# Background attention stages merged into one step per conv tile, and a fourth PSUM copy on ScalarE

## Chip, cores and metric

One Trainium2 chip, all 8 NeuronCores. Each core runs the same program on its own slice of the batch (one prompt of 2048 tokens, and 16 of the 128 sample sequences with 4 new tokens each); the cores exchange nothing. The metric is device time in microseconds (us) of the slowest core.

## What is computed

Two layers of a decoder with three parallel branches. Cut to what matters here:

```python
h = rmsnorm(x); z = h @ w_in                      # 11 slices of width 1024
u = cc * hc                                        # gated short conv
y = conv_w[0]*u[t-2] + conv_w[1]*u[t-1] + conv_w[2]*u[t]
conv_br = (bc * y * silu(gc)) @ w_br_conv
pool_br = (pooled(hp) * silu(gp)) @ w_br_pool      # windows 2, 4, 8, 16
s = q . mem_k / 16;  p = softmax(s);  o = p . mem_v
att_br  = (o * silu(ga)) @ w_br_att
x = x + (sig(mc)*conv_br + sig(mp)*pool_br + sig(ma)*att_br) @ w_out
```

The prompt computes its own `mem_k`, `mem_v` (256 entries). The sample sequences read theirs from a cache, `cache_mem_k` and `cache_mem_v`: per core and layer 16 sequences x 256 entries x 4 heads x 256 values, of each.

## The kernel before

The prompt is worked in two halves of 1024 tokens. Half 0 holds the tiles P0 and P1 (512 columns each) and S (the 64 sample columns); half 1 holds P2 and P3. For each half and each layer the phases follow one another: (half 0 only: the prompt's keys and values), norm, (half 0 only: `sample_pre_att`), `conv_phase`, `pool_phase`, `att_phase`, merge, out. Every engine runs its instructions in the order in which this Python code records them; a tracker adds the semaphore waits. So the recorded order is the schedule, and an instruction that waits holds up all that stands behind it on its engine.

Weights come in blocks of 512 KB (as bf16) through a ring of 7 slots, `wring`. Their DMAs, and those of the cache, are issued by GpSimd (POOL) on one queue; `ws_release(n)` issues the next n of them.

`conv_phase` takes blocks of channels J = 0 to 3, in each two chunks `jj`, in each the tiles of the half. One turn of the inner loop, an *iteration* here, is: 32 matmuls into four PSUM banks (hc, cc, bc, gc; 8 matmuls each), copies out of PSUM on ScalarE (ACT), the product `u` and the conv taps on VectorE (DVE), a halo copy `halo_out` of the last columns of `u` on POOL, and then `bg_drain`, which records some background steps. Half 0 has 24 iterations per layer, in the order P, P, S, P, P, S and so on; J ends behind iterations 5, 11, 17 and 23 (counted from 0), where `ws_release(4)` stands.

The background steps are the sample attention. There are 16 units u = 0 to 15 per layer (one head, four sequences). For each: `st_L(u)` loads 512 KB of K (`Kq`, read from `ck`) and 512 KB of V (`Vq`, from `cv`) into one of two buffers that lie in `mgR`; `st_T(u)` transposes K by 16 TensorE transposes into two banks, which are copied into `KTq` (one copy on ACT, one on DVE); `st_S(u)` makes the scores and ACT their exponential; `st_O(u)` makes the sums over V, and DVE copies them to `doS`; `st_E` closes a head. Before, `bg` holds 52 small steps in the order T0, S0, O0 with L2, T1, S1, O1 with L3, ...; two are taken per conv iteration, so 48 go in the conv phase and the last four in the pool phase.

Of the kernel before, what the change touches and what calls it, by code (L numbers as in the profile page):

```python
# [8 lines left out]
AF = mybir.ActivationFunctionType  # L9
ALU = mybir.AluOpType  # L10
# [190 lines left out]
def build_program():  # L201
# [30 lines left out]
    with es:  # L232
# [46 lines left out]
        def rB(b, lo=0, hi=512):  # L279
            return ("B%d" % b, lo * 4, hi * 4)  # L280
# [341 lines left out]
        def sample_pre_att(l):  # L622
            t = HALVES[0][2]
            n = t.n
            hrd = [rA("hT", kc, t.col, n) for kc in range(KC)]
            rhs = [hT[:, kc, t.col:t.col + n] for kc in range(KC)]
            for hh in range(4):
                rq, rga = ws_take("sq%d" % hh), ws_take("sga%d" % hh)
                for dc in range(2):
                    c = 2 * hh + dc  # L630
                    cs = slice(dc * 128, (dc + 1) * 128)
                    b = balloc()
                    mm(banks[b][:, 0:n], [(wring[:, rq, kc, cs], rhs[kc]) for kc in range(KC)],
                       hrd + [rW(rq)], [rB(b, 0, n)], name="mm_sq")
# [11 lines left out]
            def st_L(u):
                hh, qd, kb = u // 4, u % 4, u % 2
                ksrc = ck[l, 4 * qd:4 * qd + 4, :, hh, :].rearrange("b (m p) d -> p b m d", p=128)
                vsrc = cv[l, 4 * qd:4 * qd + 4, :, hh, :].rearrange("b (m p) d -> p b m d", p=128)
                dma("pool", Kq[kb], ksrc, "Kq%d" % kb, [], [R_KQ[kb]], name="ld_K")  # L650
                dma("pool", Vq[kb], vsrc, "Vq%d" % kb, [], [R_VQ[kb]], name="ld_V")

            def st_T(u):
                kb = u % 2
                for hb in range(2):
                    bb = balloc()
                    items_ = []
                    bv = banks[bb][:, :].bitcast(BF16)
                    for bl in range(2):
                        for dc in range(2):  # L660
                            for mc in range(2):
                                c0 = (bl * 2 + dc) * 256 + mc * 128
                                items_.append((bv[:, c0:c0 + 128], Kq[kb][:, 2 * hb + bl, mc, dc * 128:(dc + 1) * 128], identb[:, :]))
                    tr_multi(items_, [R_KQ[kb], "identb"], [rB(bb)], name="tr_K")
                    outv = KTq[:, 2 * hb:2 * hb + 2, :, :]
                    inv = bv[:, 0:1024].rearrange("p (b c m) -> p b c m", b=2, c=2)
                    evac(hb, outv, inv, [rB(bb)], rKTq(hb), name="ev_KT")
                    bfree(bb)

            def st_S(u):  # L670
# [13 lines left out]
            def st_O(u):  # L684
                hh, qd, kb = u // 4, u % 4, u % 2
                pq = pqS[:, kb, :]
                r_pq = rG("pqS", kb, 16)
                b = balloc()
                groups = []
                for bl in range(4):  # L690
                    groups.append((banks[b][:, bl:16:4],
                                   [(ones_1[:, :], pq[:, bl * 8 + mc * 4: bl * 8 + mc * 4 + 4]) for mc in range(2)]))
                mm_multi(groups, [r_pq, "ones_1"], [rB(b, 0, 16)], name="mm_dens")
                for dc in range(2):
                    groups = []
                    for bl in range(4):
                        groups.append((banks[b][:, 16 + dc * 16 + bl: 16 + (dc + 1) * 16:4],
                                       [(Vq[kb][:, bl, mc, dc * 128:(dc + 1) * 128], pq[:, bl * 8 + mc * 4: bl * 8 + mc * 4 + 4])
                                        for mc in range(2)]))
                    mm_multi(groups, [r_pq, R_VQ[kb]], [rB(b, 16 + dc * 16, 32 + dc * 16)], name="mm_os")  # L700
                outv = doS[:, hh, :, :].rearrange("p w (t b) -> p w t b", b=16)[:, :, :, 4 * qd:4 * qd + 4]
                inv = banks[b][:, 0:48].rearrange("p (w t b) -> p w t b", w=3, t=4)
                ew("dve", "copy", [rB(b, 0, 48)], [rG("doS", hh, 192)], out=outv, in_=inv, name="ev_do")
                bfree(b)

            def st_E(hh):
# [5 lines left out]
                    ew("dve", "tt", [rG("doS", hh, 192), rG("sgaS", c, 64)], [rA("aA", c, t.col, n)],  # L712
                       out=aA[:, c, t.col:t.col + n], in0=doS[:, hh, 1 + dc, :], in1=sgaS[:, c, :], op=ALU.mult, name="aA_s")

            st_L(0)
            st_L(1)
            for u in range(16):
                bg.append(lambda u=u: st_T(u))
                bg.append(lambda u=u: st_S(u))

                def o_and_l(u=u):
                    st_O(u)
                    if u + 2 < 16:
                        st_L(u + 2)
                bg.append(o_and_l)
                if u % 4 == 3:
                    bg.append(lambda hh=u // 4: st_E(hh))

        def conv_phase(l, half):
            tiles = HALVES[half]  # L730
# [8 lines left out]
            for J in range(4):  # L739
                rh, rc_, rb, rg = ws_take("hc%d" % J), ws_take("cc%d" % J), ws_take("bc%d" % J), ws_take("gc%d" % J)  # L740
                for jj in range(2):
                    j = 2 * J + jj
                    cs = slice(jj * 128, (jj + 1) * 128)
                    for t in tiles:
                        n, su = t.n, t.su
                        p = it % 2
                        it += 1
                        S_hc, S_u, S_sg, S_y, S_y2, S_bc = [6 * p + k for k in range(6)]
                        hrd = [rA("hT", kc, t.col, n) for kc in range(KC)]
                        rhs = [hT[:, kc, t.col:t.col + n] for kc in range(KC)]  # L750
                        b_h, b_c, b_b, b_g = balloc(), balloc(), balloc(), balloc()
# [11 lines left out]
                        else:  # L763
                            ew("pool", "copy", [rG("uH", l * 8 + j, 2)], [r_head], out=ue[:, 0:2], in_=uH[:, l, j, :], name="halo_in")
                        act(sview(S_hc, n), banks[b_h][:, 0:n], AF.Copy, [rB(b_h, 0, n)], [rS(S_hc, 0, n)], name="ev_hc")
                        ew("dve", "tt", [rB(b_c, 0, n), rS(S_hc, 0, n)], [r_body], out=ue[:, 2 * su:2 * su + n],
                           in0=banks[b_c][:, 0:n], in1=sview(S_hc, n), op=ALU.mult, name="u")
                        act(sview(S_bc, n), banks[b_b][:, 0:n], AF.Copy, [rB(b_b, 0, n)], [rS(S_bc, 0, n)], name="ev_bc")
                        act(sview(S_sg, n), banks[b_g][:, 0:n], AF.Silu, [rB(b_g, 0, n)], [rS(S_sg, 0, n)], name="silu_gc")
                        bfree(b_h, b_c, b_b, b_g)  # L770
                        if t.kind == "S":
                            ew("pool", "copy", [rS(S_u, n, n + 32)], [rG("cvSo", j, 32)], out=cvSo[:, j, :], in_=ue[:, n:n + 32], name="halo_out")
                        else:
                            ew("pool", "copy", [rS(S_u, n, n + 2)], [rG("uH", l * 8 + j, 2)], out=uH[:, l, j, :], in_=ue[:, n:n + 2], name="halo_out")
                        y = sview(S_y, n)
                        y2 = sview(S_y2, n)
                        ew("dve", "ts", [r_all, "vt"], [rS(S_y, 0, n)], out=y, in0=ue[:, 0:n], s1=vcol(V_CW, l * 24 + 0 * 8 + j),
                           s2=None, op0=ALU.mult, name="y0")
                        ew("dve", "stt", [r_all, "vt", rS(S_y, 0, n)], [rS(S_y2, 0, n)], out=y2, in0=ue[:, su:su + n],
                           scalar=vcol(V_CW, l * 24 + 1 * 8 + j), in1=y, op0=ALU.mult, op1=ALU.add, name="y1")  # L780
                        ew("dve", "stt", [r_all, "vt", rS(S_y2, 0, n)], [rS(S_y, 0, n)], out=y, in0=ue[:, 2 * su:2 * su + n],
                           scalar=vcol(V_CW, l * 24 + 2 * 8 + j), in1=y2, op0=ALU.mult, op1=ALU.add, name="y2")
                        ew("dve", "tt", [rS(S_bc, 0, n), rS(S_sg, 0, n)], [rS(S_y2, 0, n)], out=y2, in0=sview(S_bc, n), in1=sview(S_sg, n),
                           op=ALU.mult, name="bsg")
                        ew("dve", "tt", [rS(S_y2, 0, n), rS(S_y, 0, n)], [rA("aC", j, t.col, n)], out=aC[:, j, t.col:t.col + n],
                           in0=y, in1=y2, op=ALU.mult, name="aC")
                        bg_drain(2)
                ws_release(4)
            if half == 0:
                store_rows(lambda c: cvSo[:, c, :], 32, o_cvs[l], lambda c: rG("cvSo", c, 32), 10)  # L790
# [3 lines left out]
        def pool_phase(l, half):  # L794
# [102 lines left out]
            def stage_b(itm):  # L897
# [11 lines left out]
                    bfree(b)  # L909
                if itm["last"]:  # L910
                    ws_release(3)
                bg_drain(2)

            for k in range(len(items) + 1):
                if k < len(items):
# [289 lines left out]
```

How the kernel before makes its waits and increments, by code:

```python
    def emit(self, eng_name, eng, sems, dma_sems):  # L165
        waited = {}
        for o in self.streams[eng_name]:
            need = {}
            for p in o.deps:
                if p.dma_key is not None:
                    key, val, sem = ("d", p.dma_key), p.dma_val, dma_sems[p.dma_key]
                else:
                    key, val, sem = ("e", p.eng), p.val, sems[p.eng]
                if key not in need or need[key][0] < val:
                    need[key] = (val, sem)
            for key, (val, sem) in need.items():
                if waited.get(key, 0) >= val:
                    continue
                waited[key] = val
                eng.wait_ge(sem, val)
            ins = o.fn(eng)
            if o.dma_key is not None:
                ins.then_inc(dma_sems[o.dma_key], 16)
            elif o.inc:
                ins.then_inc(sems[o.eng], 1)
# [952 lines left out]
        @block.sync  # L1138
        def _(e):
            T.emit("sp", e, sems, dma_sems)
            for k in all_keys:
                e.wait_ge(dma_sems[k], 16 * T.dma_cnt[k])
```

## Time and profile before

| | before |
|---|---|
| runs | 2530.27 and 2704.44 us, median 2617.36 us |
| the profiled execution, its own time | 2541.16 us |
| its span, slowest of 8 cores (core 1) | 2539.4 us; the others 2507.6 to 2534.8 us |
| TensorE (PE) busy | 2142.3 us, 84% of the span |
| DVE / ACT / POOL busy | 1222.2 / 693.3 / 398.5 us |
| mean granted TensorE clock, core 1 | 0.916 |
| DMA, software queue (weights, K, V) | 178.28 MB |

The median shown lies between two runs that are 7% apart, so the profiled execution's own time, 2541 us, is what one execution is set against. In the trace, conv phase half 0 of layer 0 ends at 393 us (its iteration 3 starts at 184.8 us), that of layer 1 at 1106.6 us (iteration 3 at 898.4 us); conv phase of half 1, layer 0, runs from 1571.6 to 1684.8 us.

### The profile page before, as it was taken

Reading aid. Unit: us, or ns where it says so; the run is one execution under the profiler, and the core shown is the slowest. Engines: PE = TensorE matmul, PEld = TensorE weight load, DVE = VectorE, ACT = ScalarE, POOL = GpSimd, SP = SyncE. Lnnn points to the kernel's source line nnn. Section 1 sums busy time; section 2 is a strip of 40 time slices with the busy share of each in tenths; the row PEclk is TensorE's granted clock in tenths of the full one; section 3 lists DMA queues with packets and bytes.
Section 4 is the critical chain, followed back from the end, with each engine's and each line's share of the span. In section 5 each row is a group of like instructions: output and inputs, shape, how many; then the busy total and the mean of one; then the engine's idle time right before and its main releaser. Section 6 shows DMA issues by size and latency. Waiting matters only on the chain.

```text
span 2539.4 us, 36504 instructions; the slowest of 8 cores (2507.6 to 2539.4 us)
## 1 busy us (share of the span) xinstructions
PE 2142.3 (84%) x12808; PEld 1066.7 (42%) x12808; DVE 1222.2 (48%) x1938; ACT 693.3 (27%) x1260; POOL 398.5 (16%) x660
## 2 busy tenths in 40 slices
PE   3557869899996478688999966999999999999995
PEld 2424434444444235344444433444444444444443
DVE  1413436683333334347743345556833375765334
ACT  1313434331113134342311123223311222232112
POOL 1111212101111122222101100222011112300100
PEclk9768979999998688799999977999999999999997
DMA  8898966635567989756545633556366626645631
GB/s 147 107 121 90 117 77 91 91 50 67 67 92 108 118 100 111 91 88 87 67 51 68 81 76 95 67 72 88 50 74 77 83 34 82 85 60 67 76 50 66
DMA packets 370329, 208.95 MB, mean 82 GB/s; under 512 B 7684, under 2 KB 358020, under 8 KB 370120
## 3 DMA queue, kind: packets, MB, share of 16 engines
q0 software_dynamic: 353792, 178.28, 57.5%
q1 hardware_dynamic: 16360, 28.35, 3.7%
q8 instruction: 107, 1.75, 0.3%
q14 instruction: 70, 0.57, 0.1%
HBM read 371.08 MB, written 15.21 MB: 152 GB/s over the span
## 4 chain that ended last, share of the span: by engine, by line
PE 75%; DVE 9%; DMA 9%; ACT 4%; issue 3%; POOL 1%; DVEq 0%; SPq 0%; ACTq 0%; POOLq 0%
PE bank L331 71%; DMA wring<-w_in 3%; DMA mgR<-ck 3%; PE bank L353 3%; DVE scr L386 2%; ACT scr L364 2%; DVE scr L374 2%; DMA scr<-x_p 2%; ACT L364 1%; PE bank L343 1%; DVE hT L381 1%; DVE xT L381 1%; DVE scr L381 1%; DVE scr L384 1%; DVE aP L381 0%
## 5 line engine op out<-in xcount | busy, mean ns | idle before, releaser
L331 PE MATMUL bank<-hT,wring 128*128 128x512 bf16 (+1 forms) x7040 | 1381.0, 354 | 81.7 <-DMA wring<-w_in 55.4
L331 PEld LDWEIGHTS bank<-hT,wring 128*128 128x128 bf16 x7040 | 616.0, 101 | 784.2 <-issue 164.8
L364 ACT ACTIVATE scr<-bank 128x512 f32<-128x512 f32 (+5 forms) x930 | 494.1, 553 | 1496.0 <-PE bank L331 1279.3
L374 DVE TENSOR_TENSOR scr<-bank,scr 128x512 f32<-128x512 f32 x320 | 189.0, 596 | 593.8 <-ACT scr L364 418.1
L374 DVE TENSOR_TENSOR scr<-scr 128x512 f32<-128x512 f32 (+6 forms) x360 | 219.5, 610 | 218.7 <-ACT scr L364 171.8
L394 POOL DMA_DIRECT2D wring<-w_in x192 | 168.8, 886 | 883.7 <-PE bank L331 880.5
L364 ACT ACT_TABLE_LOAD x81 | 103.9, 1283 | 142.1 <-PE bank L331 88.7
L331 PE MATMUL bank<-aC,wring 128*128 128x512 bf16 (+1 forms) x640 | 131.4, 349 | 2.5 <-DVE aA L374 2.5
L331 PE MATMUL bank<-aA,wring 128*128 128x512 bf16 (+1 forms) x640 | 127.3, 342 | 0.0
L331 PE MATMUL bank<-aP,wring 128*128 128x512 bf16 (+1 forms) x640 | 127.3, 342 | 0.0
L381 DVE SCALAR_TENSOR_TENSOR scr<-scr,vt 128x512 f32<-128x512 f32 (+2 forms) x176 | 111.7, 641 | 18.0 <-DVE scr L381 0.6
L331 PE MATMUL bank<-mgR,wring 128*128 128x512 bf16 (+1 forms) x640 | 115.5, 342 | 2.8 <-DVE mgR L374 1.9
L386 DVE RECIPROCAL scr<-bank 128x512 f32<-128x512 f32 x32 | 107.2, 3349 | 0.0
L384 DVE COPY scr<-bank 128x256 f32<-128x256 f32 (+4 forms) x97 | 55.0, 576 | 105.6 <-PE bank L353 55.8
L381 DVE SCALAR_TENSOR_TENSOR scr<-scr 128x512 bf16<-128x512 f32 (+2 forms) x144 | 91.9, 638 | 12.1
L381 DVE SCALAR_TENSOR_TENSOR scr<-scr,bank 128x512 f32<-128x512 f32 x64 | 44.0, 687 | 102.9 <-ACT scr L364 102.9
L384 POOL COPY uH<-scr 128x2 f32<-128x2 f32 x64 | 24.0, 375 | 437.4 <-DVE scr L374 437.4
L331 PE MATMUL bank<-scr,ones_m 128*128 128x512 bf16 (+2 forms) x136 | 42.5, 482 | 56.6 <-ACT scr L364 34.8
L331 PE MATMUL bank<-scr,wring 128*128 128x256 bf16 (+2 forms) x288 | 57.2, 340 | 38.7 <-DVE scr L381 37.0
L353 PE MATMUL bank<-identf,scr 128*128 128x128 f32 (+2 forms) x216 | 45.7, 362 | 46.3 <-DMA scr<-x_p 39.4
L331 PEld LDWEIGHTS bank<-aC,wring 128*128 128x128 bf16 x640 | 56.0, 99 | 66.3 <-issue 7.6
L331 PEld LDWEIGHTS bank<-mgR,wring 128*128 128x128 bf16 x640 | 53.7, 98 | 64.2 <-issue 4.7
(79 smaller groups left out, 1338.9 us busy)
## 6 DMA issues: line engine op xcount, KB each, us to landing
wring<-w_in POOLq DMA_DIRECT2D x192, 512.0 KB, 7.8
mgR<-ck POOLq DMA_DIRECT2D x32, 512.0 KB, 7.7
mgR<-cv POOLq DMA_DIRECT2D x32, 512.0 KB, 8.0
wring<-w_kv POOLq DMA_DIRECT2D x16, 512.0 KB, 10.4
scr<-x_p SPq DMA_DIRECT2D x32, 256.0 KB, 4.7
wring<-w_bc POOLq DMA_DIRECT2D x16, 512.0 KB, 7.5
wring<-w_bp POOLq DMA_DIRECT2D x16, 512.0 KB, 8.4
wring<-w_ba POOLq DMA_DIRECT2D x16, 512.0 KB, 8.4
```

Source lines behind the costliest of these rows:

```text
L331: ins = pe.matmul(out_ap, l, r, start=(i == 0), stop=(i == n - 1))
L343: ins = pe.matmul(out_ap, l, r, start=(i == 0), stop=(i == n - 1))
L353: ins = pe.transpose(o, i, idn)
L364: return a.activation(out=out, in_=in_, func=func, **kw)
L374: return e.tensor_tensor(out=kw["out"], in0=kw["in0"], in1=kw["in1"], op=kw["op"])
L381: return e.scalar_tensor_tensor(out=kw["out"], in0=kw["in0"], scalar=kw["scalar"], in1=kw["in1"], op0=kw["op0"], op1=kw["op1"])
L384: return e.tensor_copy(kw["out"], kw["in_"])
L386: return e.reciprocal(kw["out"], kw["in_"])
L394: return q.dma_start(out=out, in_=in_)
```

## The change

1. **Order of the background steps.** `bg` now holds 18 steps, `macro(-1)` to `macro(16)`, one taken per conv iteration (the pool phase too takes one, of an empty list). `macro(k)` records S(k), then O(k-1), then the load L(k+1), then the end of a head where one is due, then T(k+1).
2. **First loads.** `st_L(0)` and `st_L(1)` are recorded ahead of the sample projections and no longer behind them.
3. **Copies moved.** Both copies of the transposed K, and the copy to `doS`, are on ACT and no longer on DVE.
4. **Conv.** `cc` too is copied out of PSUM by ACT (`ev_cc`); `u` reads that copy, and is recorded behind the four copies. The scratch tiles shrink from six to five per iteration: the conv taps write over the copies of hc and cc.

```diff
-                    evac(hb, outv, inv, [rB(bb)], rKTq(hb), name="ev_KT")
+                    evac(0, outv, inv, [rB(bb)], rKTq(hb), name="ev_KT")
...
-                ew("dve", "copy", [rB(b, 0, 48)], [rG("doS", hh, 192)], out=outv, in_=inv, name="ev_do")
+                act(outv, inv, AF.Copy, [rB(b, 0, 48)], [rG("doS", hh, 192)], name="ev_do")
...
-            st_L(0)
-            st_L(1)
-            for u in range(16):
-                bg.append(lambda u=u: st_T(u))
-                bg.append(lambda u=u: st_S(u))
...
+            def macro(k):
+                if 0 <= k < 16:
+                    st_S(k)
+                if 0 <= k - 1 < 16:
+                    st_O(k - 1)
+                    if k - 1 + 2 < 16:
+                        st_L(k - 1 + 2)
+                    if (k - 1) % 4 == 3:
+                        st_E((k - 1) // 4)
+                if k + 1 < 16:
+                    st_T(k + 1)
+            for k in range(-1, 17):
+                bg.append(lambda k=k: macro(k))
...
-                        ew("dve", "tt", [rB(b_c, 0, n), rS(S_hc, 0, n)], [r_body], out=ue[:, 2 * su:2 * su + n],
-                           in0=banks[b_c][:, 0:n], in1=sview(S_hc, n), op=ALU.mult, name="u")
+                        act(sview(S_cc, n), banks[b_c][:, 0:n], AF.Copy, [rB(b_c, 0, n)], [rS(S_cc, 0, n)], name="ev_cc")
...
+                        ew("dve", "tt", [rS(S_cc, 0, n), rS(S_hc, 0, n)], [r_body], out=ue[:, 2 * su:2 * su + n],
+                           in0=sview(S_cc, n), in1=sview(S_hc, n), op=ALU.mult, name="u")
...
-                        bg_drain(2)
+                        bg_drain(1)
```

On PE, from conv iteration 1 of layer 0 on, before. The matmuls on `hT,wring` with 512 or 64 columns are conv iterations of a P or an S tile; `bank<-identb,mgR` is T, `bank<-qsbS,scr` is S, and the two on `pqS` together are O.

```order
L331 MATMUL bank<-hT,wring 128x512 x32
L343 MATMUL bank<-pqS,ones 128x4 x8
L343 MATMUL bank<-pqS,mgR 128x4 x16
L353 MATMUL bank<-identb,mgR 128x128 x16
L331 MATMUL bank<-hT,wring 128x64 x32
L343 MATMUL bank<-qsbS,scr 128x4 x16
L343 MATMUL bank<-pqS,ones 128x4 x8
L343 MATMUL bank<-pqS,mgR 128x4 x16
L331 MATMUL bank<-hT,wring 128x512 x32
L353 MATMUL bank<-identb,mgR 128x128 x16
L343 MATMUL bank<-qsbS,scr 128x4 x16
```

The same engine in the changed kernel, from iteration 2 (an S tile) on.

```order
L331 MATMUL bank<-hT,wring 128x64 x32
L343 MATMUL bank<-qsbS,scr 128x4 x16
L343 MATMUL bank<-pqS,ones 128x4 x8
L343 MATMUL bank<-pqS,mgR 128x4 x16
L353 MATMUL bank<-identb,mgR 128x128 x16
L331 MATMUL bank<-hT,wring 128x512 x32
L343 MATMUL bank<-qsbS,scr 128x4 x16
L343 MATMUL bank<-pqS,ones 128x4 x8
L343 MATMUL bank<-pqS,mgR 128x4 x16
L353 MATMUL bank<-identb,mgR 128x128 x16
```

Behind every conv iteration S, O and T now follow one another, each of another unit: S(k), O(k-1), T(k+1). Before, S followed directly on its own T, or O on its own S, in most iterations.

On POOL, the queue that issues the loads, before: the start of the conv phase. `wring<-w_in` are weight blocks, `mgR<-ck` and `mgR<-cv` are K and V of one unit, `uH<-scr` and `cvSo<-scr` are `halo_out` of a P and of an S tile.

```order
L394 DMA wring<-w_in 128x8x256 x15
L394 DMA mgR<-ck 128x8x256
L394 DMA mgR<-cv 128x8x256
L394 DMA mgR<-ck 128x8x256
L394 DMA mgR<-cv 128x8x256
L388 MEMSET scr 128x2
L384 COPY uH<-scr 128x2
L384 COPY scr<-uH 128x2
L384 COPY uH<-scr 128x2
L394 DMA mgR<-ck 128x8x256
L394 DMA mgR<-cv 128x8x256
```

The same engine in the changed kernel, from the halo copy of iteration 1 on.

```order
L384 COPY uH<-scr 128x2
L384 COPY scr<-ucS 128x32
L384 COPY cvSo<-scr 128x32
L394 DMA mgR<-ck 128x8x256
L394 DMA mgR<-cv 128x8x256
L388 MEMSET scr 128x2
L384 COPY uH<-scr 128x2
L394 DMA mgR<-ck 128x8x256
L394 DMA mgR<-cv 128x8x256
L384 COPY scr<-uH 128x2
```

The first K and V after the two initial pairs are issued in iteration 2 (before: in iteration 1), and each pair stands behind the halo copy of the very iteration whose macro reads that K on PE; before, the T that reads a K came one or two iterations behind its issue.

On ACT, the changed kernel from conv iteration 0 on. `scr<-bank 128x512` and `128x64` are the conv copies (four per iteration, three before), `128x1024` the copies of the transposed K, `pqS` the exponential, `doS` the copy of the sums.

```order
L364 ACTIVATE scr<-bank 128x512 x4
L364 ACTIVATE scr<-bank 128x1024 x2
L364 ACTIVATE scr<-bank 128x512 x4
L364 ACTIVATE pqS<-bank 128x32
L364 ACTIVATE scr<-bank 128x1024 x2
L364 ACTIVATE scr<-bank 128x64 x4
L364 ACTIVATE pqS<-bank 128x32
L364 ACTIVATE doS<-bank 128x12x4
L364 ACTIVATE scr<-bank 128x1024 x2
```

Behind each iteration ACT now has the two K copies ahead of the conv copies of the next one; before, one of the two stood on DVE.

## Rows read from the trace of the kernel before

**Rows 1.** The page, its first line: span and cores.

```profile
span 2539.4 us, 36504 instructions; the slowest of 8 cores (2507.6 to 2539.4 us)
```

**Rows 2.** Three windows: busy us (count) of PE, PEld, DVE, ACT, POOL; PEclk, DMA, GB/s.

```profile
184.80:393.30 208.50, 152.50 (x1405) 85.44 (x1402) 81.11 (x167) 76.42 (x115) 43.26 (x82) 0.84 0.82 95
898.40:1106.60 208.20, 157.18 (x1401) 86.61 (x1400) 81.34 (x167) 76.42 (x115) 43.60 (x82) 0.83 0.76 94
1571.60:1684.80 113.20, 113.16 (x521) 51.13 (x522) 71.90 (x103) 29.88 (x49) 26.98 (x47) 0.98 0.40 54
```

**Rows 3.** PE's waits, 184.8 to 393.3 us: for whom, total us, times, longest.

```profile
PE bank L331 <- DMA wring<-w_in: 16.9, 3, 9.0
PE bank L343 <- DVE scr L384: 15.6, 6, 3.5
PE bank L343 <- ACT pqS L364: 12.9, 7, 1.9
PE bank L343 <- DVE scr L374: 8.3, 3, 4.1
```

**Rows 4.** Timeline of PE: start, duration, what, in brackets the idle before.

```profile
249.07 7.07 PE L331 MATMUL bank<-hT,wring 128*128 128x512 bf16 x32
...
297.03 1.87 PE L353 MATMUL bank<-identb,mgR 128*128 128x128 bf16 x16 [1.26 <-DMA mgR<-ck]
298.69 8.64 PE L331 MATMUL bank<-hT,wring 128*128 128x512 bf16 x32
307.16 0.56 PE L343 MATMUL bank<-qsbS,scr 128*128 128x4 bf16 x16
309.67 0.34 PE L343 MATMUL bank<-pqS,ones 128*128 128x4 bf16 x8 [1.95 <-ACT pqS L364]
309.88 0.54 PE L343 MATMUL bank<-pqS,mgR 128*128 128x4 bf16 x16
...
922.33 1.10 PE L331 MATMUL bank<-hT,wring 128*128 128x64 bf16 x32
```

**Rows 5.** Timeline of POOL: K's issues, and one halo copy of an S tile.

```profile
175.69 0.88 POOL L394 DMA_DIRECT2D mgR<-ck  x1 [0.42 <-PE bank L331]
...
181.95 0.21 POOL L384 COPY cvSo<-scr 128x32 f32<-128x32 f32 x1 [2.44 <-DVE scr L374]
182.46 0.88 POOL L394 DMA_DIRECT2D mgR<-ck  x1 [0.31 <-PE bank L343]
...
305.43 0.87 POOL L394 DMA_DIRECT2D mgR<-ck  x1 [0.44 <-issue]
```

**Rows 6.** DMA issues at 888.8, 384.2, 952.8 us: size, us to landing.

```profile
mgR<-ck POOLq DMA_DIRECT2D x1, 512.0 KB, 8.0
...
mgR<-ck POOLq DMA_DIRECT2D x1, 512.0 KB, 6.3
...
mgR<-ck POOLq DMA_DIRECT2D x1, 512.0 KB, 5.5
```

**Rows 7.** DMA issues at 277.8 and 991.6 us, behind four weight blocks.

```profile
mgR<-ck POOLq DMA_DIRECT2D x1, 512.0 KB, 19.1
...
mgR<-ck POOLq DMA_DIRECT2D x1, 512.0 KB, 13.4
```

**Rows 8.** Groups of ACT by form, 120 to 480 us: count, busy us, mean ns.

```profile
L364 ACT ACTIVATE scr<-bank 128x512 f32<-128x512 f32 x80 | 47.6, 597 | 148.5 <-PE bank L331 139.6 <-DVE aP L381 6.8 <-DVE doS L384 1.1
...
L364 ACT ACTIVATE scr<-bank 128x1024 bf16<-128x1024 bf16 x16 | 16.3, 1019 | 16.5 <-PE bank L353 16.4
L364 ACT ACTIVATE scr<-bank 128x64 f32<-128x64 f32 x40 | 7.1, 230 | 9.1 <-DVE aP L381 4.9 <-PE bank L331 2.7 <-DVE doS L384 1.3
```

**Rows 9.** Timeline of PE: the first transposes of layers 0 and 1.

```profile
165.12 1.87 PE L353 MATMUL bank<-identb,mgR 128*128 128x128 bf16 x16 [14.00 <-DMA mgR<-ck]
...
878.72 1.87 PE L353 MATMUL bank<-identb,mgR 128*128 128x128 bf16 x16 [10.61 <-DMA mgR<-ck]
```

**Rows 10.** A window ahead of layer 1's conv phase; columns as in rows 2.

```profile
833.00:840.50 7.50, 1.96 (x38) 1.99 (x39) 5.18 (x14) 1.09 (x2) 0.00 (x0) 0.50 0.00 0
```

More of the change, by code:

```diff
@@ L626, in sample_pre_att, with st_L @@
             rhs = [hT[:, kc, t.col:t.col + n] for kc in range(KC)]
+            def st_L(u):
+                hh, qd, kb = u // 4, u % 4, u % 2
+                ksrc = ck[l, 4 * qd:4 * qd + 4, :, hh, :].rearrange("b (m p) d -> p b m d", p=128)
+                vsrc = cv[l, 4 * qd:4 * qd + 4, :, hh, :].rearrange("b (m p) d -> p b m d", p=128)
+                dma("pool", Kq[kb], ksrc, "Kq%d" % kb, [], [R_KQ[kb]], name="ld_K")
+                dma("pool", Vq[kb], vsrc, "Vq%d" % kb, [], [R_VQ[kb]], name="ld_V")
+            st_L(0)
+            st_L(1)
             for hh in range(4):
@@ L644, in sample_pre_att @@
                 ws_release(2)
[L646 to L651, printed above, removed]
             def st_T(u):
@@ L713, in st_E @@
                        out=aA[:, c, t.col:t.col + n], in0=doS[:, hh, 1 + dc, :], in1=sgaS[:, c, :], op=ALU.mult, name="aA_s")
-            st_L(0)
-            st_L(1)
-            for u in range(16):
-                bg.append(lambda u=u: st_T(u))
-                bg.append(lambda u=u: st_S(u))
[L721 to L727, printed above, removed]
+            def macro(k):
[11 more added lines that the diff above has]
+                bg.append(lambda k=k: macro(k))
         def conv_phase(l, half):
@@ L747, in conv_phase @@
                         it += 1
-                        S_hc, S_u, S_sg, S_y, S_y2, S_bc = [6 * p + k for k in range(6)]
+                        S_hc, S_cc, S_u, S_sg, S_bc = [5 * p + k for k in range(5)]
                         hrd = [rA("hT", kc, t.col, n) for kc in range(KC)]
@@ L774, in conv_phase @@
                             ew("pool", "copy", [rS(S_u, n, n + 2)], [rG("uH", l * 8 + j, 2)], out=uH[:, l, j, :], in_=ue[:, n:n + 2], name="halo_out")
-                        y = sview(S_y, n)
-                        y2 = sview(S_y2, n)
-                        ew("dve", "ts", [r_all, "vt"], [rS(S_y, 0, n)], out=y, in0=ue[:, 0:n], s1=vcol(V_CW, l * 24 + 0 * 8 + j),
+                        ya = sview(S_hc, n)
+                        yb = sview(S_cc, n)
+                        ew("dve", "ts", [r_all, "vt"], [rS(S_hc, 0, n)], out=ya, in0=ue[:, 0:n], s1=vcol(V_CW, l * 24 + 0 * 8 + j),
@@ L778, in conv_phase @@
                            s2=None, op0=ALU.mult, name="y0")
[L779 to L782, printed above, removed]
@@ L783, in conv_phase @@
-                        ew("dve", "tt", [rS(S_bc, 0, n), rS(S_sg, 0, n)], [rS(S_y2, 0, n)], out=y2, in0=sview(S_bc, n), in1=sview(S_sg, n),
+                        ew("dve", "stt", [r_all, "vt", rS(S_hc, 0, n)], [rS(S_cc, 0, n)], out=yb, in0=ue[:, su:su + n],
+                           scalar=vcol(V_CW, l * 24 + 1 * 8 + j), in1=ya, op0=ALU.mult, op1=ALU.add, name="y1")
+                        ew("dve", "stt", [r_all, "vt", rS(S_cc, 0, n)], [rS(S_hc, 0, n)], out=ya, in0=ue[:, 2 * su:2 * su + n],
+                           scalar=vcol(V_CW, l * 24 + 2 * 8 + j), in1=yb, op0=ALU.mult, op1=ALU.add, name="y2")
@@ L784, in conv_phase @@
+                        ew("dve", "tt", [rS(S_bc, 0, n), rS(S_sg, 0, n)], [rS(S_cc, 0, n)], out=yb, in0=sview(S_bc, n), in1=sview(S_sg, n),
                            op=ALU.mult, name="bsg")
-                        ew("dve", "tt", [rS(S_y2, 0, n), rS(S_y, 0, n)], [rA("aC", j, t.col, n)], out=aC[:, j, t.col:t.col + n],
-                           in0=y, in1=y2, op=ALU.mult, name="aC")
-                        bg_drain(2)
+                        ew("dve", "tt", [rS(S_hc, 0, n), rS(S_cc, 0, n)], [rA("aC", j, t.col, n)], out=aC[:, j, t.col:t.col + n],
+                           in0=ya, in1=yb, op=ALU.mult, name="aC")
@@ L911, in stage_b @@
                     ws_release(3)
-                bg_drain(2)
+                bg_drain(1)
             for k in range(len(items) + 1):
```

## The prediction

> **What bounds the kernel now.** I read the busy table, the windows, the waits of TensorE (PE), then the timelines. Conv phase of half 1 shows what the arithmetic costs: 16 prompt iterations in 113.2 us, PE busy 113.16 us, granted clock 0.98, so 7.1 us each, and PE is the bound [rows 2]. In half 0 the 21 iterations from number 3 on (14 prompt, 7 sample tiles) take 208 us in either layer, with PE busy for only 152 to 157 us of it and a granted clock of 0.84 and 0.83 [rows 2]. By the first figure 14 prompt iterations are 99 us, 7 sample ones at 1.1 us [rows 4] are 8. The rest is the background attention: its own matmuls, PE's waits, and matmuls at 1.2 GHz after them. In layer 0 PE waits 15.6 us for DVE's copy of the transposed K (S behind its own T), 12.9 for the exponential (O behind its own S), 8.3 for DVE's late products and 16.9 for weights [rows 3]. None of this list is a wait for K: once running, K is loaded an iteration or two ahead of its T. Only the first T of each layer waits for it, 14.0 and 10.6 us [rows 9].
>
> **What the change takes out.** With S(k), O(k-1), T(k+1) behind each iteration, S reads copies that were made an iteration ago and O an exponential of an iteration ago: the 36.8 us per layer of the three L343 waits go. T(0) finds its K: the first four loads are issued before the sample projections, when the queue stands idle (DMA share 0.00 over 7.5 us in layer 1, [rows 10]). In layer 1 I follow it through: iteration 0 ends at 878.7 - 10.6 = 868.1 us, about 1 us later now since the weights queue behind the loads; then T(0), iteration 1, S(0), T(1), iteration 2, S(1), O(0) and the wait for K(2) by the terms below bring iteration 3 to about 895 us, against 898.4. I take 3.5 us gained per layer. Layer 0 saved 3.4 us more of a wait but has less idle queue, so the same.
>
> **What it adds: a wait for K in every step.** macro(k) records the load L(k+1) and, two lines on, T(k+1), which reads that K. On POOL the K load stands behind the halo copy of the same iteration, and that behind `u`. PE executes in order, so it stands at T(k+1) until a load has landed that was issued only in the middle of this very iteration. From iteration 2 to 15 there are 14 such loads per layer, 28 in all. The period from one K's landing to the next is then not PE's work but this chain:
>
> - *Prompt iteration.* From the start of a T that waited to the next K issue: 305.43 - 297.03 = 8.4 us [rows 4, 5]; in layer 0's first one 175.69 - 165.12 = 10.6 [rows 5, 9], less an S of 0.56 and its wait for a 1.02 us copy [rows 4, 8], 9.0. I take 8.7. The new ACT copy of cc lies in this chain, since `u` waits for it: 0.6 us [rows 8] and 0.1 for the hand-over. Then K's landing. Lone loads took 5.5, 6.3 and 8.0 us [rows 6]; I take the mean, 6.6, bounds 5.5 and 8.0. With 0.15 us from landing to start: 8.7 + 0.7 + 6.6 + 0.15 = 16.1 us. PE is ready sooner: T to conv start 1.66, conv 8.64, S 0.56, O 0.9 [rows 4], together 11.7. It waits 4.4 us.
> - *Sample iteration.* Its conv is 1.1 us [rows 4], so PE is ready after 4.2. ACT must first copy K twice, 1.02 each [rows 8], now both on ACT; the second starts when T is done. With two 0.23 us copies [rows 8], `u`, the halo copy and 0.5 us to the issue [rows 5], the load goes out some 4.6 us after T's start (an estimate from these rows) and lands 6.6 later: 11.3 us. PE waits 7 us.
> - *Behind the ends of J* (iterations 5 and 11) four weight blocks go into the queue ahead of the next K. K issued behind such blocks took 19.1 and 13.4 us [rows 7], 9.7 over 6.6 on average; it will now be issued some 5 us later than there, so I add 5 us each, 10 per layer (bounds 0 and 20).
>
> From K(2)'s landing to K(15)'s there are 9 prompt and 4 sample iterations: 9 x 16.1 + 4 x 11.3 + 10 = 200.1 us, which is also the way from the start of iteration 3 to that of iteration 16. The remaining eight iterations are free of loads: 10.1 (prompt, still at 1.2 GHz, S, O), 2.6 (sample, a short wait, O), 9 (prompt, with 2 us for its gc weights, of which a wait now averages 5.6 [rows 3], but with K and V ahead in the queue), then 7 + 1.1 + 7 + 7 + 1.1: 44.9. Together 245.0 us where 208.4 stand now: +36.6 per layer. With the 3.5 of the start, and 3.5 that leave the pool phase (T, S, O and a wait are no longer drained there, sized as in [rows 4]), +29.6 per layer, 59 us in all.
>
> **A rule against a row.** The lone loads show 5.5 to 8.0 us for 512 KB written, 1 MB read [rows 6]. The Trainium skill, page "DMA: Bandwidth & Descriptors", section "Anatomy of one DMA — SWDGE (gpsimd) path", fits such a DMA by about 2.0 us plus its bytes over 436 GB/s, an estimate of 3.2 us here by the bytes written and 4.4 by those read. No load of K in this trace came near. By that price the 28 steps would lose 2.2 to 3.4 us each, and the sum would end at 2505 to 2538 us instead; I go by the rows.
>
> **What is moved at no cost.** In half 1 the fourth copy adds 16 x 0.6 = 9.6 us per layer to ACT's 29.9 of 113 us [rows 2]; PE covers it, and `u` is a step off PE's path there. In half 0 ACT is busy 76 of 208 us, and gets about 0.6 per prompt iteration and one 1.02 us copy per unit more: covered by PE's waits, except where they stand in the chains above. DVE is relieved of work of which it has 81 of 208 us; it bounds nothing here, so that gains nothing by itself. The scratch tiles that are written over are touched again two iterations later; nothing waits for that.
>
> **The sum.** The profiled execution took 2541.2 us, its span 2539.4 [rows 1]; 2541 + 59 = **2600 us**, +2.3%. The shown median, 2617, is that of two runs 7% apart, and I do not build on it. About 2%, 51 us, is what a measurement of this kernel can tell from no change, so the forecast lies just beyond.
>
> **Rivals.**
>
> 1. *K lands sooner when alone in the queue.* Place: the 28 loads. Every microsecond is worth 28 us. From 6.3 us down the result reads as no change; at 5.5, the fastest row [rows 6], it is 2600 - 28 x 1.1 = 2569 us; break-even is at 6.6 - 59/28 = 4.5 us, below which the kernel ends faster than before. The rule of the Trainium skill above names such a price. Against it: 8.0 us in a nearly idle queue.
> 2. *The clock stays up.* The prompt chain has conv start at 1.2 GHz: 8.64 us after a wait for K, 7.07 without one [rows 4]. If PE kept 2.4 GHz through waits of 4.4 us, the first half of conv would be some 2 us shorter in nine iterations a layer: -36, 2564 us. Against it: the waits of this stretch, none over 4.1 us but those for weights, already hold its mean at 0.84 [rows 3], and the new ones are as long in every iteration.
> 3. *It does what its form suggests,* and no T waits. Then the queue is the bound: at 95 GB/s for a share of 0.82 [rows 2] a full queue moves 116 GB/s; 13 units of 1.05 MB and 8 weight blocks of 0.52 MB take 154 us, with the tail 199 against 208, 2508 us; if the queue were faster still, PE's own work would give some 2400. This needs K to land within 2 us of its issue in a prompt iteration and before its issue in a sample one; the order of the program rules it out.
> 4. *Worse:* loads of 8.0 us, 28 x 1.4 = +39, or 20 us per layer at the ends of J: 2640 to 2660 us.
>
> **How the numbers follow.** Forecast, 2585 to 2630 us: 0.52. Rival 1 down to 5.5 us, rival 2, or half of each, 2545 to 2585: 0.30. Below that, down to no change or a little less: 0.06. Rival 3 or a landing far below 5.5, faster than 2490: 0.05. Rival 4: 0.07. What lies above 2592 us is slower by over 2%: most of the forecast and all of rival 4, 0.53; within 2%: 0.42; faster: 0.05. The range from 2548 (both the fast landing and about half of the clock) to 2645 us leaves out 2 in 10.
>
> **What would show it.** In the changed trace: T waiting for `mgR<-ck` some 28 times, 170 us in all, by about 4 us behind prompt and 7 behind sample tiles; the L343 waits for DVE and ACT nearly gone; one K issue per iteration, 16 and 11 us apart; iteration 16 about 200 us behind iteration 3, the rest of the phase in 45; a granted clock in this stretch below 0.84; conv of half 1 still 113 us. I am wrong if T does not wait (then my reading of the order is), if the period is shorter with K at 5.5 us (rival 1), or if the clock stays up (rival 2).

## Result

| | before | after |
|---|---|---|
| median of the runs | 2542.78 us (10) | 2582.06 us (11) |
| ratio to before, 95% interval | | 1.0176 (1.0156 to 1.0195) |
| profiled execution / its span | 2541.16 / 2539.4 us | 2580.9 / 2579.4 us |
| mean of the eight cores' spans | 2522.9 us | 2569.9 us |
| granted TensorE clock, slowest core, layer 0, iteration 3 to the end of the conv phase | 0.84 | 0.79 |
| granted TensorE clock, T(2) to T(15), mean of cores and layers | | 0.77 |

T(2) to T(15) is, in the changed kernel, the way from the transposes of unit 2 to those of unit 15: iterations 3 to 15, 13 *rounds* from one T to the next. In the kernel before, unit 15 stands in the pool phase, so the stretch has no counterpart there.

The change makes the kernel slower, by 1.8%. The median of 2617 us shown ahead of the prediction stood on two runs of which one was disturbed; with more runs the kernel before is at 2543 us, next to the 2541 us on which the sum was built.

The page of the changed kernel: its first line, the chain of work that ended last by engine and by line, and the group of T's transposes (busy us, mean ns; idle before, and what ended it).

```profile
span 2579.4 us, 36585 instructions; the slowest of 8 cores (2562.1 to 2579.4 us)
...
PE 72%; DMA 13%; DVE 9%; issue 3%; ACT 3%; POOL 0%; DVEq 0%; SPq 0%; ACTq 0%; POOLq 0%
PE bank L331 68%; DMA mgR<-ck 8%; PE bank L353 4%; DVE scr L374 3%; DVE scr L386 3%; ACT scr L364 2%; DMA wring<-w_in 2%; DMA scr<-x_p 2%; DVE hT L381 1%; DVE xT L381 1%; DVE scr L381 1%; DVE aP L381 0%; DMA o_mk<-scr 0%; DVE aA L374 0%; ACT L364 0%
...
L353 PE MATMUL bank<-identb,mgR 128*128 128x128 bf16 x512 | 55.4, 295 | 159.0 <-DMA mgR<-ck 159.0
```

The loads of K now make 8% of the chain (3% before), and T has waited 159 us for them. PE's waits in the conv phases of layer 0 and, in the second answer, layer 1 (total us, times, longest) show where: 14 times per layer. The waits of S and O [rows 3], 36.8 us in layer 0 before, are down to one each, 2.0 and 1.7 us.

```profile
PE bank L353 <- DMA mgR<-ck: 80.9, 14, 10.5
PE bank L331 <- DMA wring<-w_in: 21.1, 3, 13.2
PE bank L343 <- ACT scr L364: 2.0, 1, 2.0
...
PE bank L343 <- ACT doS L364: 1.7, 1, 1.7
...
PE bank L353 <- DMA mgR<-ck: 78.1, 14, 8.6
```

Windows of the slowest core (columns as in [rows 2]): layer 0 from iteration 3 to the end of the conv phase, which [rows 2] gave 208.5 us; its part with loads and its part without; and conv of half 1.

```profile
181.50:416.30 234.80, 159.16 (x1466) 94.44 (x1464) 69.98 (x138) 105.27 (x168) 43.92 (x78) 0.79 0.67 84
181.50:370.80 189.30, 116.22 (x1147) 73.42 (x1145) 46.77 (x93) 86.50 (x131) 37.50 (x60) 0.76 0.76 95
370.80:416.30 45.50, 42.93 (x322) 21.03 (x320) 23.21 (x45) 18.77 (x38) 6.42 (x18) 0.92 0.29 39
...
1607.80:1720.20 112.40, 111.81 (x512) 50.02 (x511) 70.88 (x103) 38.89 (x64) 25.40 (x45) 0.99 0.40 53
```

The second window is where the waits for K stand: 189 us for 13 iterations, at a DMA share of 0.76, where 1.10 is reached in a run shown below. Half 1, which got the fourth copy too, takes 112.4 us where it took 113.2. One round on PE, the counterpart of [rows 4]:

```profile
269.19 1.86 PE L353 MATMUL bank<-identb,mgR 128*128 128x128 bf16 x16 [5.73 <-DMA mgR<-ck]
270.86 7.85 PE L331 MATMUL bank<-hT,wring 128*128 128x512 bf16 x32
278.54 0.56 PE L343 MATMUL bank<-qsbS,scr 128*128 128x4 bf16 x16
278.96 0.34 PE L343 MATMUL bank<-pqS,ones 128*128 128x4 bf16 x8
279.16 0.54 PE L343 MATMUL bank<-pqS,mgR 128*128 128x4 bf16 x16
283.22 1.87 PE L353 MATMUL bank<-identb,mgR 128*128 128x128 bf16 x16 [3.51 <-DMA mgR<-ck]
```

and POOL in the same stretch, with the halo copies and the issues of K and V:

```profile
263.22 0.87 POOL L394 DMA_DIRECT2D mgR<-ck  x1 [0.26 <-issue]
264.09 0.88 POOL L394 DMA_DIRECT2D mgR<-cv  x1
...
276.87 0.18 POOL L384 COPY uH<-scr 128x2 f32<-128x2 f32 x1 [11.79 <-DVE scr L374]
277.32 0.87 POOL L394 DMA_DIRECT2D mgR<-ck  x1 [0.27 <-issue]
```

PE is through with O at 279.7 us; the K that its next T reads went out at 277.3, just behind the halo copy, and lands 5.8 us later at 283.1. S and O themselves wait for nothing.

By stretches, each the mean of the eight cores (T(0) starts where the first `bank<-identb,mgR` does, and so on; the end of the conv phase is the transposes that store `cvSo`):

| us | before | after | difference |
|---|---|---|---|
| start to T(0), layer 0 | 160.5 | 155.8 | -4.7 |
| T(0) to end of conv, layer 0 | 225.4 | 253.5 | +28.1 |
| pool phase, layer 0 | 85.2 | 81.7 | -3.5 |
| out phase of layer 0 to T(0) of layer 1 | 135.8 | 131.0 | -4.8 |
| T(0) to end of conv, layer 1 | 221.8 | 253.1 | +31.3 |
| pool phase, layer 1 | 85.4 | 83.9 | -1.5 |
| from layer 1's out phase to the end | 1087.0 | 1090.6 | +3.6 |

The phases left out are 1.5 us shorter together; the sum is +47. The slowest core moved by 40 only, since in the kernel before the slowest was slow in this very stretch (228 us in both layers).

### The profile page after: what moved, and what is told of

It is laid out like the page before. It is cut to its first block, busy times and chain, and to the rows that moved or that the text cites. A ratio compares the mean times of both kernels' runs of the same rounds, so it can differ in the third digit from the quotient of the medians.

```text
span 2579.4 us, 36585 instructions; the slowest of 8 cores (2562.1 to 2579.4 us)
## 1 busy us (share of the span) xinstructions
PE 2143.8 (83%) x12808; PEld 1079.0 (42%) x12808; DVE 1198.1 (46%) x1874; ACT 768.9 (30%) x1404; POOL 404.2 (16%) x660
## 4 chain that ended last, share of the span: by engine, by line
PE 72%; DMA 13%; DVE 9%; issue 3%; ACT 3%; POOL 0%; DVEq 0%; SPq 0%; ACTq 0%; POOLq 0%
PE bank L331 68%; DMA mgR<-ck 8%; PE bank L353 4%; DVE scr L374 3%; DVE scr L386 3%; ACT scr L364 2%; DMA wring<-w_in 2%; DMA scr<-x_p 2%; DVE hT L381 1%; DVE xT L381 1%; DVE scr L381 1%; DVE aP L381 0%; DMA o_mk<-scr 0%; DVE aA L374 0%; ACT L364 0%
## 5 line engine op out<-in xcount | busy, mean ns | idle before, releaser
L364 ACT ACTIVATE scr<-bank 128x512 f32<-128x512 f32 (+7 forms) x1042 | 566.5, 565 | 1507.3 <-PE bank L331 1203.9
L374 DVE TENSOR_TENSOR scr<-scr 128x512 f32<-128x512 f32 (+11 forms) x440 | 267.2, 607 | 503.6 <-ACT scr L364 453.9
L374 DVE TENSOR_TENSOR scr<-bank,scr 128x512 f32<-128x512 f32 (+1 forms) x240 | 141.3, 596 | 408.2 <-ACT scr L364 408.2
L353 PE MATMUL bank<-identb,mgR 128*128 128x128 bf16 x512 | 55.4, 295 | 159.0 <-DMA mgR<-ck 159.0
L353 PEld LDWEIGHTS bank<-identb,mgR 128*128 128x128 bf16 x512 | 48.3, 136 | 161.3 <-issue 160.8
```

The costliest lines, as they stand in the source:

```text
L353: ins = pe.transpose(o, i, idn)
L364: return a.activation(out=out, in_=in_, func=func, **kw)
L374: return e.tensor_tensor(out=kw["out"], in0=kw["in0"], in1=kw["in1"], op=kw["op"])
```

## Experiments

Three accounts of the loss were set against each other: the *chain* (T waits for a load issued in its own iteration), the *queue* (14 units in 14 iterations are too much for the DMA queue, whatever the order) and the *copies* (ScalarE has too much to do).

**K two iterations ahead.** V stays where it was, K of unit k+3 is issued behind T(k+1), which frees its buffer.

```diff
                     if k - 1 + 2 < 16:
-                        st_L(k - 1 + 2)
+                        st_LV(k - 1 + 2)
...
                 if k + 1 < 16:
                     st_T(k + 1)
+                    if k + 3 < 16:
+                        st_LK(k + 3)
```

> The changed kernel, with K and V of a unit loaded apart: V(k+1) is still issued behind O(k-1), but K(k+3) is issued directly behind T(k+1), which frees its buffer, two iterations ahead of its own T. Nothing else differs. Theory (chain): the changed kernel's time from the T that waits for K(2) to T(15), 188 us per layer in the mean of its cores, is 13 rounds of T, conv to the halo copy, issue, landing. With the issue two iterations earlier the 28 waits of T for K (80.9 us in layer 0, 78.1 in layer 1) all but vanish; what is left is PE's own work (9 x 9.6 + 4 x 3.6 = 101 us) or the queue (36 transfers of 2.65 to 4.3 us, 95 to 155 us), whichever is longer. So 110 to 155 us there, and 2450 to 2520 us in all, faster than the kernel before by 1 to 3.5%. Rival (queue): K comes late because 14 units are now loaded in 14 iterations, and the queue is full whatever the order of issue; then the waits only move, to T, O or the weights, and the time stays at 2570 to 2590 us. Rival (copies): ScalarE's extra copies set the pace; then too 2570 to 2590 us.

Measured: ratio to before 0.9696 (0.9655 to 0.9737), 2460 us in the profiled execution. T(2) to T(15) took 134.7 us instead of 188. PE's waits in that stretch and the tail of layer 0, and the stretch's window (T(2) to about T(15)):

```profile
PE bank L331 <- DMA wring<-w_in: 20.1, 3, 9.2
PE bank L343 <- ACT scr L364: 10.9, 4, 2.7
PE bank L343 <- ACT doS L364: 1.7, 1, 1.7
PE bank L353 <- DMA mgR<-ck: 1.5, 1, 1.5
```

```profile
167.50:303.00 135.50, 105.20 (x1141) 62.72 (x1139) 45.77 (x93) 83.10 (x129) 35.23 (x59) 0.84 1.10 130
```

The waits for K are gone with the same bytes and the same copies. The queue and the copies each expected 2570 to 2590 us, so neither explains the loss. Only here is the queue near full, at 130 GB/s and a DMA share of 1.10, where the changed kernel stood at 95 and 0.76. This version beats both kernels.

**V ahead of K: the same wait, made longer.**

```diff
-                dma("pool", Kq[kb], ksrc, "Kq%d" % kb, [], [R_KQ[kb]], name="ld_K")
                 dma("pool", Vq[kb], vsrc, "Vq%d" % kb, [], [R_VQ[kb]], name="ld_V")
+                dma("pool", Kq[kb], ksrc, "Kq%d" % kb, [], [R_KQ[kb]], name="ld_K")
```

> The changed kernel with the two lines of a unit's load exchanged: V is issued first, then K. V's buffer is free only behind O(k-1) on TensorE, so K, behind it on the same queue, is issued later by the rest of the conv matmuls, S and O, and lands behind V's transfer. The same bytes, the same work, the same T. Theory (chain): a round grows by 3 us to the issue and 0.9 + 2.7 us for V ahead, some 6.5 us behind a prompt tile, and 3.5 behind a sample tile: 9 x 6.5 + 5 x 3.5 = 76 us per layer, 2680 to 2740 us in all. Rival (queue): the bytes are the same, so the time stays within 20 us of 2582. Rival (copies): no change either.

Measured: 2698 us in the profiled execution, a single one without an interval, against 2581 for the changed kernel. The order of the two issues alone moves the stretch T(2) to T(15) from 188 to 245 us in either layer. PE's waits in layer 0, and POOL holding K back behind V, which waits for O on PE:

```profile
PE bank L353 <- DMA mgR<-ck: 145.9, 14, 11.9
```

```profile
188.82 0.18 POOL L384 COPY uH<-scr 128x2 f32<-128x2 f32 x1 [17.35 <-DVE scr L374]
192.40 0.88 POOL L394 DMA_DIRECT2D mgR<-cv  x1 [3.39 <-PE bank L343]
193.26 0.89 POOL L394 DMA_DIRECT2D mgR<-ck  x1
```

A prompt round grew from 14.85 to 20.46 us, a sample round from 10.94 to 14.76: the time answers to the moment of K's issue.

**Undoing the conv copy** in the changed kernel.

```diff
-                        act(sview(S_cc, n), banks[b_c][:, 0:n], AF.Copy, [rB(b_c, 0, n)], [rS(S_cc, 0, n)], name="ev_cc")
+                        ew("dve", "tt", [rB(b_c, 0, n), rS(S_hc, 0, n)], [r_body], out=ue[:, 2 * su:2 * su + n],
+                           in0=banks[b_c][:, 0:n], in1=sview(S_hc, n), op=ALU.mult, name="u")
...
-                        ew("dve", "tt", [rS(S_cc, 0, n), rS(S_hc, 0, n)], [r_body], out=ue[:, 2 * su:2 * su + n],
-                           in0=sview(S_cc, n), in1=sview(S_hc, n), op=ALU.mult, name="u")
```

> The changed kernel with the conv body of the kernel before: u reads cc from PSUM and waits for the copy of hc alone, three copies on ScalarE. The order of the background steps, the early first loads and the K copies on ScalarE stay. Theory (chain): the copy of cc (0.6 us) stands between the matmuls of cc and the halo copy behind which K is issued, in 9 prompt iterations per layer, and 0.25 us in 4 sample ones; without it each round is shorter by that, 5 to 7 us per layer, 2568 to 2574 us in all. Rival (copies): ScalarE's load is the cost; undoing the larger half of it takes half or more of the 40 us away, 2560 us or less. Rival (queue): no change, 2578 to 2585 us.

Measured: 1.0097 (1.0062 to 1.0132), 2565 us. T(2) to T(15) fell to 181.5 us, 6.6 per layer, as the chain has it. From the start of a T to the next K issue a prompt round went from 8.66 to 7.92 us: the copy costs 0.74 us there. The total, 2565 us, lies between the ranges of the chain and of the copies. It fell by 16 us on the slowest core and by 19 in the mean of the cores. The two conv phases give 12.5 us of the 19; the rest is spread over the other phases in pieces of about 2 us or less.

**Undoing the K copies** in the changed kernel.

```diff
-                    evac(0, outv, inv, [rB(bb)], rKTq(hb), name="ev_KT")
+                    evac(hb, outv, inv, [rB(bb)], rKTq(hb), name="ev_KT")
```

> The changed kernel with one of the two copies of the transposed K, and the copy to doS, back on VectorE; the rest as changed. Theory (chain): behind a prompt tile ScalarE is done with both copies before the matmuls of hc are, so nothing changes there; behind a sample tile (5 rounds per layer) the second copy of 1.02 us no longer stands ahead of the conv copies and u, and K is issued up to 1 us sooner: 2 to 5 us per layer, 2572 to 2578 us. Rival (copies): all 40 us hang on ScalarE's load; undoing the other half of it takes 15 us or more away.

Measured: 1.0169 (1.0152 to 1.0185): not to be told from the change. Sample rounds went from 10.94 to 10.73 us, prompt ones from 14.85 to 14.80. I had put this copy into the sample chain with 1.02 us; most of it was not there (T to K's issue in sample rounds: 4.17 us, then 3.97).

**The order alone, the copies alone, the first loads alone,** each on the kernel before. The first takes `macro` and the single drain, the second all copies on ACT and the new conv body, the third only this:

```diff
+            st_L(0)
+            st_L(1)
             for hh in range(4):
                 rq, rga = ws_take("sq%d" % hh), ws_take("sga%d" % hh)
...
-            st_L(0)
-            st_L(1)
             for u in range(16):
```

> The kernel before with the order of the background steps alone: macro(k) with S(k), O(k-1), L(k+1), T(k+1), one per conv iteration. First loads, copies and conv body stay as before. Theory (chain): the order carries the whole loss and more. From the changed kernel (ratio 1.018) take off what undoing the conv copy gave (0.008) and the K copies (0.001), and put back what the early first loads alone gave (0.0046): 1.013 to 1.014, 2570 to 2576 us. Rival (the parts only hurt together): 2545 us or less, ratio under 1.005.

> The kernel before with the moved copies alone: both K copies and the doS copy on ScalarE, and cc copied out of PSUM by ScalarE; order of the background steps, loads and waits as before. Theory (chain): the loss of the change is in the order of the loads, not in the copies; here S stands behind its own T and now waits for two copies on one engine, 2.04 us, or for VectorE no more: within 10 us of the kernel before, 2530 to 2552 us. Rival (copies): ScalarE's load is the cost, 2565 us or more.

> The kernel before with one part of the change alone: the loads of units 0 and 1 issued ahead of the sample projections. The small background steps, two per iteration, and the copies stay as before. Theory (chain): the first T no longer waits 10 to 14 us for K, the weights of iteration 0 come a little later; the changed kernel's first T starts 4.7 us earlier in layer 0 and 4.8 us earlier, from the layer before on, in layer 1 (means of its cores). The same gain here: about 9 us, 2530 to 2536 us against 2540, ratio 0.996 to 0.998. If the loads only push the weights back, no change.

Measured: the order alone 1.0159 (1.0128 to 1.0189), the copies alone 0.9979 (0.9964 to 0.9994), the first loads alone 0.9954 (0.9927 to 0.9980). The order alone loses as much as the whole change, within the intervals; the other two parts are small gains by themselves. The parts do not simply add: with the order alone T(2) to T(15) takes 180 us, with the copies on top 188, and the early first loads give some 9 us back. The conv copy that costs 0.8% inside the chain costs nothing outside it, as far as the copies alone show. PE's waits with the order alone, layer 0, then with the copies alone:

```profile
PE bank L353 <- DMA mgR<-ck: 87.2, 15, 14.2
```

```profile
PE bank L343 <- ACT scr L364: 21.9, 11, 3.1
PE bank L331 <- DMA wring<-w_in: 13.9, 2, 7.3
PE bank L343 <- ACT pqS L364: 12.9, 7, 2.0
```

In the second, S waits 21.9 us for ScalarE where it waited 15.6 and 8.3, 23.9 together, for VectorE [rows 3]: the wait changed its engine.

**Matmuls in the wait,** to price the clock. Eight matmuls of 512 columns, read by nothing, ahead of each waiting T of the changed kernel.

```diff
+                if 1 <= k < 15:
+                    bf = balloc()
+                    mm(banks[bf][:, 0:512], [(identb[:, :], hT[:, kc, 0:512]) for kc in range(KC)],
+                       [rA("hT", kc, 0, 512) for kc in range(KC)] + ["identb"], [rB(bf, 0, 512)], name="fill")
+                    bfree(bf)
                 if k + 1 < 16:
                     st_T(k + 1)
```

> The changed kernel with eight more matmuls of 512 columns behind O and ahead of each T that waits for its K (14 per layer). Their result is read by nothing. They stand in PE's wait of 3.5 to 7 us, so they delay no T as long as they take less than that: 1.7 us at 2.4 GHz, 3.4 at 1.2. Theory (the clock is a part of a round): the granted clock in the stretch T(2) to T(15), 0.76 in the changed kernel, rises to 0.9 or more; T takes 1.05 us for 1.87 and the matmuls of hc and cc some 1 us less, so each prompt round shrinks by 1 to 2 us and each sample round by 0.5 to 1: 11 to 23 us per layer, 2535 to 2560 us in all. Rival (the round is issue and landing, whatever the clock): 2575 to 2590 us. If the filler delays T, more than 2590 us.

Measured: 1.0143 (1.0086 to 1.0199), 2570 us. The granted clock from T(2) to T(15) rose from 0.77 to 0.875 (means of the cores and layers), a prompt round shrank by 0.52 us, a sample round by 0.26, and a round behind an end of J grew by 0.42. PE in a round that stayed at 2.4 GHz throughout, and POOL's K issue in it:

```profile
190.02 1.05 PE L353 MATMUL bank<-identb,mgR 128*128 128x128 bf16 x16 [3.18 <-DMA mgR<-ck]
190.91 7.07 PE L331 MATMUL bank<-hT,wring 128*128 128x512 bf16 x32
...
198.84 1.89 PE L331 MATMUL bank<-hT,identb 128*128 128x512 bf16 x8
```

```profile
196.66 0.89 POOL L394 DMA_DIRECT2D mgR<-ck  x1
```

Here the issue follows T by 6.6 us, and so it does in 24 of the 112 prompt rounds. All 24 are iterations 4 and 10, which follow another prompt round. In the changed kernel the issue in these two iterations came 8.33 us behind T in the mean, and the round took 14.42 us; in the 24 it took 12.72, with K landing as fast as before (5.94 us, then 5.96). So a clock that stays at 2.4 GHz is worth 1.7 us in a prompt round. The other 88 took 14.77 us in the mean, little less than without filler. Both expectations missed in part: the clock term exists, and a filler of this size collects less than a third of it.

**What is left of the early K.** The version with K ahead, with the conv copy undone; and that one with the weights of the next J issued ahead of V and K.

```diff
+                        if jj == 1 and t is tiles[-1]:
+                            ws_release(4)
                         bg_drain(1)
-                ws_release(4)
```

> The changed kernel with K loaded two iterations ahead (as in the run with split loads, 2460 us) and with the conv body of the kernel before (three copies on ScalarE). Theory (chain): with K early, the copy of cc is no longer between anything and PE, so undoing it brings little: the stretch T(2) to T(15) stays at the 134 to 135 us that the queue sets (36 transfers in 134 us, 3.7 us each, DMA share 1.10); 2452 to 2462 us. Rival (copies): ScalarE still sets a part, S waited 12.8 us in layer 0 for its copies in five sample iterations; a shorter ScalarE queue takes 5 us or more per layer, 2450 us or less.

> As the run with split loads and the conv body of before, and at the end of each J the four weight blocks are issued ahead of that iteration's V and K loads. Theory: with K early, the largest waits left are those for the gc weights behind the ends of J, 8.7 and 9.2 us in layer 0 of the split run, where V and K stand ahead of the weights in the queue. Two transfers of 2.6 to 3.4 us fewer ahead take some 6 us from each of two such waits per layer, as far as the queue is not full: 0 to 24 us, 2430 to 2460 us. If the full queue is what is left, the wait moves to O or T and the time stays at 2455 to 2462 us.

Measured: 0.9703 (0.9682 to 0.9724) and 0.9701 (0.9682 to 0.9720), both not to be told from 0.9696. With K early the conv copy is worth nothing that these runs can show, and weights sent first only move the wait: a round behind an end of J fell from 21.3 to 12.6 us, and the other prompt rounds rose from 9.5 to 11.6. PE's waits of the second in layer 0 and its window:

```profile
PE bank L331 <- DMA wring<-w_in: 28.2, 7, 11.6
PE bank L353 <- DMA mgR<-ck: 13.7, 5, 3.1
PE bank L343 <- DMA mgR<-cv: 10.8, 2, 5.7
PE bank L343 <- ACT scr L364: 7.4, 3, 2.7
```

```profile
167.00:301.00 134.00, 96.77 (x1065) 62.68 (x1075) 43.44 (x90) 76.31 (x115) 34.94 (x58) 0.82 1.10 126
```

T and O now wait for K and V. T(2) to T(15) takes 133 and 132 us in these two runs, in the mean of cores and layers, against 135 before. The queue's throughput is read from this as the next bound; that is not shown, since no run took bytes away.

## Why the prediction was right or wrong

The time, 2582 us, lies in the range, and the mechanism is the one forecast; its size was not. Forecast were +59 us on 2541; the medians moved by 39, the profiled executions by 40. I gave 0.53 to slower by over 2%; the ratio lies below that bound with its whole interval. The forecast of 2600 was a loss against 2541; against the shown median of 2617, which more runs did not bear out, it reads as a gain.

- *The wait in every step: right.* 28 waits, 159 us; forecast 28 and 170. Splitting the loads removes it, holding K back lengthens it, the order alone brings it.
- *The prompt round: mis-sized, and this is the step that failed.* Means over eight cores and both layers (periods from the start of one T to the next, issue from POOL's row, landing from the DMA's):

| us | forecast | measured | rounds |
|---|---|---|---|
| T to the next K issue, prompt | 8.7 + 0.7 = 9.4 | 8.66 | 112 |
| of which the copy of cc | 0.7 | 0.74 | |
| K's landing, prompt | 6.6 | 6.06 | 112 |
| prompt round | 16.1 | 14.85 | 112 |
| T to the next K issue, sample | 4.6 | 4.17 | 64 |
| K's landing, sample | 6.6 | 6.64 | 64 |
| sample round | 11.3 | 10.94 | 64 |
| K's landing behind an end of J | 6.6 + 5 | 11.13 | 32 |
| round behind an end of J | 16.1 + 5 | 20.17 | 32 |

  Per layer that is 7 x 14.85 + 2 x 20.17 + 4 x 10.94 = 188 us in place of 200: 24 us in all, where the whole gap between forecast and result is 19 (the pool phases, 2 us short of their forecast gain, and the unsettled 3.6 us below go the other way). Of the 1.25 us that the prompt round was too long, the way to the issue has 0.74 and the landing 0.54.

  The 8.7 came from two rounds of the kernel before [rows 4, 5, 9], one behind a wait for K of 14.0 us and one behind a wait of 1.26. The windows of the 5 us from the start of T, first of these two and then of two rounds of the changed kernel, show the granted clock (third number from the end), and POOL the K issue of the latter two:

```profile
165.12:170.12 5.00, 4.05 (x37) 2.72 (x38) 0.69 (x1) 2.50 (x3) 0.00 (x0) 0.50 1.22 147
297.03:302.03 5.00, 5.00 (x25) 2.92 (x26) 1.03 (x3) 1.02 (x1) 0.94 (x2) 0.52 0.86 100
...
195.25:200.25 5.00, 5.00 (x24) 2.88 (x25) 0.00 (x0) 1.94 (x2) 0.00 (x0) 0.50 0.50 67
283.22:288.22 5.00, 5.00 (x29) 3.09 (x30) 0.65 (x4) 2.53 (x3) 0.00 (x0) 0.71 0.57 77
```

```profile
204.56 0.88 POOL L394 DMA_DIRECT2D mgR<-ck  x1
...
291.23 0.88 POOL L394 DMA_DIRECT2D mgR<-ck  x1
```

  Both rounds of the kernel before were at 1.2 GHz in nearly all of this. The two of the changed kernel issue K 9.3 and 8.0 us behind T, and so it goes over all 112 prompt rounds: 9.35 us in the 39 at 0.50 to 0.52, 8.02 in the 36 at 0.68 or more; the mean clock is 0.61. The forecast of 9.4 is right for the first kind and was taken for every round. The landing, 6.6, was a mean of three rows, one of 8.0 us [rows 6].
- *The start: near* (iteration 3 begins 2.7 us sooner than before in layer 0 and, counted from the out phase of the layer before, 3.7 sooner in layer 1; forecast 3.5 each). *The tail: right*, 45.5 us from T(15) to the end of conv, forecast 44.9 and 1.66. *The ends of J: right*, 11.13 us to landing, forecast 11.6. *The pool phase*: -3.5 and -1.5, forecast -3.5 each. *Half 1*: no cost in its conv phase, as forecast.
- *Rival 1, K lands sooner:* in part what happened, 6.26 us over all 192 loads that stood behind no weight block, against 6.6. The Trainium skill, page "DMA: Bandwidth & Descriptors", section "Anatomy of one DMA — SWDGE (gpsimd) path", gives a fit by which such a load takes 3.2 to 4.4 us, an estimate. The trace does not agree: the two loads of the POOL rows under the result took 5.8 us each, and the fastest of the 192 took 5.36.
- *Rival 2, the clock stays up:* it did not, 0.77; its price, some 2 us in a prompt round, was near the 1.7 us that the filled wait shows. But the forecast took the clock as down through the first half of every conv, and it came back sooner in most.
- *Rival 3, no waits for K:* excluded by the order, as forecast. Where the order is changed so that it holds, the stretch takes 135 us; I had 154 at 116 GB/s, and the queue gave 130.

Not settled: the stretch from layer 1's out phase to the end is 3.6 us longer. Cut at its conv, pool and out phases, no piece of it grew by more than 0.8 us, and nothing named here accounts for it.

## What to carry to other kernels

When stages are pipelined, look at where each stage's load is issued, not only at which stage waits for which: a load recorded two lines ahead of its reader, behind the same iteration's compute on an in-order queue, makes every iteration as long as compute to the issue plus a whole landing. Issue a load where its buffer comes free, each operand by itself, and the same pipelining turns from 1.8% slower into 3% faster. When a recurring period is to be forecast, take its terms from the mean over all rows of a kind, and read the granted clock beside each: the two rows used here both stood at the lower level.

## What was not expected of the hardware

A filler of 1.9 us of matmuls in each wait for K raised the mean granted clock from T(2) to T(15) from 0.77 to 0.875, but it worked by whole rounds: in 24 of 112 prompt rounds the clock was 1.00 in the 5 us from T on, and PE had waited 2.2 us for K before; in the other 88 it was 0.62 in the mean, behind waits of 5.3 us. Loads of 512 KB that went out behind no weight block took 5.36 us at best and 6.26 in the mean, while with K ahead and the queue near full one transfer landed every 4.0 us.
